# Token-mixing preparations inside the input projections, and head norms with roots on a few columns

## The diff under test

A new class MixIn takes the place of the plain mix projection. It asks for the 27 blocks in another order (forget gates, convolution, queries, values and output gates of the first recurrence, then the second recurrence's low-rank inputs, keys, receptances and values) and gives ScalarE and VectorE, after each block's own work, a step of the convolution, of the first recurrence's gates, or of the token mixing; TensorE does the low-rank product of the decay ahead of block 23. The stage of the convolution, that of the first recurrence's gates and that of the token mixing are gone. The other two low-rank products and the scan of the decays move into the key norm's stage. In the three head norms of a layer and that of the second block, the squares become the stationary operand, so that the sums come out with tokens on partitions, in 24 (16) columns; root and reciprocal are taken there, and TensorE spreads them back by products of a broadcast column with the identity. VectorE then reads the factors from PSUM. In the first recurrence's chunks, differences and products share three buffers in place of two and two.

```diff
+ORDER = [*range(HF, HF + 3), *range(CONV0, CONV0 + 6), *range(HQ, HQ + 3), *range(HI, HG + 3), RWA, RG,
+         *range(RK, RK + 3), *range(RR, RR + 3), *range(RV, RV + 3)]
...
+class MixIn(Project):
+    def __init__(self, phase, io, layer, norm, first_banks):
+        core = phase.core
+        super().__init__(phase, [(io["mix_in"], layer * NT_MIX + tile, KD * P) for tile in ORDER], (0, 1, 2, 3), norm,
+                         tiles_of(core.xa), lambda i: core.big[:, ORDER[i], :], first_banks=first_banks)
+        self.io, self.layer = io, layer
+        u = [core.scr[:, n, :] for n in range(5)]
...
+    def tensor_all(self, pe):
+        ph, core = self.phase, self.core
+        for i in range(self.n):
+            if i >= 4:
+                pe.wait_ge(ph["projected"], self.base + i - 3)
+            else:
+                self.first_banks(pe, i)
+            if i == 23:
+                pe.wait_ge(ph["squashed"], 1)
+                pe.wait_ge(ph["lora"], 16)
+                for m in range(3):
+                    pe.matmul(core.ps[:, 4 + m, :], self.lora_w[half(0), m * P:(m + 1) * P], core.big[half(0), RWA, :],
+                              start=True, stop=True).then_inc(ph["low_rank"], 1)
+            ready = self.norm.ready(pe) if i == 0 else None
+            ph.stream.multiply(pe, self.first + i, KD, self.x, core.ps[:, self.bank(i), :], ready)
+            self.rooted(pe, i)
+    def projected(self, engine, i):
+        engine.wait_ge(self.phase["projected"], self.base + i + 1)
+    def scalar_all(self, act):
+        self.norm.scalar_root(act)
+        link = chain(act, self.phase["step_a"])
+        for i in range(self.n):
+            self.phase.stream.split_hi(act, self.first + i + LEAD)
+            self.scalar_aside(act, i, link)
+    def scalar_aside(self, act, i, link):
+        ph, core = self.phase, self.core
+        if i == 2:
+            act.wait_ge(ph["clipped"], 1)
+            act.activation(self.gates, self.gates, ACT.Exp).then_inc(ph["exp_done"], 1)
+            link(act.activation(self.qe, self.f, ACT.Abs))
...
+        if i >= 18:
+            self.projected(act, i)
+            n, p = i - 18, core.big[:, ORDER[i], :]
+            if n >= 2:
+                act.wait_ge(ph["shifted"], n - 1)
+            act.activation(self.z[:, n % 2, 1:S + 1], p, ACT.Copy, scale=self.vec("mu", ORDER[i] - RR)).then_inc(
+                ph["dimmed"], 1)
+        if i == 21:
+            act.wait_ge(ph["shifted"], 2)
+            act.activation(core.big[half(0), RWA, :], core.big[half(0), RWA, :], ACT.Tanh).then_inc(ph["squashed"], 1)
+            act.activation(core.big[:, RG, :], core.big[:, RG, :], ACT.Sigmoid).then_inc(ph["squashed"], 1)
...
+    def vector_all(self, dve):
+        self.norm.vector_root(dve)
+        link = chain(dve, self.phase["step_v"])
+        for i in range(self.n):
+            self.vector(dve, i)
+            self.phase.stream.split_lo(dve, self.first + i + LEAD)
+            self.vector_aside(dve, i, link)
+        self.with_before(dve, self.n - 1)
+        dve.wait_ge(self.phase["shifted"], 11)
+    def with_before(self, dve, i):
+        ph, p = self.phase, self.core.big[:, ORDER[i], :]
+        n, m = i - 18, ORDER[i] - RR
+        dve.wait_ge(ph["dimmed"], n + 1)
+        if n == 0:
+            dve.wait_ge(ph["zeroed"], 1)
+        dve.scalar_tensor_tensor(p, p, self.mu_rest[:, m:m + 1], self.z[:, n % 2, 0:S], ALU.mult, ALU.add).then_inc(
+            ph["shifted"], 1)
+    def vector_aside(self, dve, i, link):
+        ph, core, p = self.phase, self.core, self.core.big
+        three = lambda a: a.rearrange("p (m t) -> p m t", m=3)
...
+        if i == 4:
+            link(dve.tensor_scalar(self.t2, self.gates, 2.0 ** 40, 60 * math.log(2), ALU.is_ge, ALU.mult))
+            dve.tensor_tensor(self.gates, self.gates, self.ke, ALU.mult).then_inc(ph["ranged"], 1)
+        if i == 5:
+            dve.wait_ge(ph["soft"], 1)
+            link(dve.scalar_tensor_tensor(self.t2, self.f, 0.0, self.t2, ALU.min, ALU.add))
+            link(dve.tensor_tensor(self.t2, self.t2, self.qe, ALU.subtract))
...
+        if i in (9, 10):
+            n = i - 9
+            w = [self.vec("conv_w", 2 * j + n) for j in range(3)]
+            link(dve.tensor_scalar(self.acc[:, n, :], self.z[:, n, 2:S + 2], w[2], self.vec("conv_b", n), ALU.mult, ALU.add))
+            link(dve.scalar_tensor_tensor(self.acc[:, n, :], self.z[:, n, 1:S + 1], w[1], self.acc[:, n, :], ALU.mult, ALU.add))
+            link(dve.scalar_tensor_tensor(self.acc[:, n, :], self.z[:, n, 0:S], w[0], self.acc[:, n, :], ALU.mult, ALU.add))
+        if i == 11:
+            dve.tensor_tensor(p[:, 0:2, :], self.acc, p[:, 0:2, :], ALU.mult).then_inc(ph["conved"], 1)
...
+        if i >= 19:
+            self.with_before(dve, i - 1)
+        if i == 26:
+            dve.wait_ge(ph["opened"], 3)
+            link(dve.tensor_scalar(self.log_w, self.log_w, -DECAY, None, ALU.mult))
...
-def short_conv(core):
...
-    sq, root = three(u[0]), three(u[1])
+    sq, roots = three(u[0]), core.small[:, 64:88]
...
-                pe.matmul(ps[:, m, :], core.c("pair"), sq[:, m, :], start=True, stop=True).then_inc(meant, 1)
+                sums_by_token(pe, core, 0, m, sq[:, m, :]).then_inc(meant, 1)
+            pe.wait_ge(inverted, 1)
+            for m in range(3):
+                spread_to_heads(pe, core, 1 + m, m, roots).then_inc(spread, 1)
...
-            for m in range(3):
-                act.wait_ge(meant, m + 1)
-                act.activation(root[:, m, :], ps[:, m, :], ACT.Sqrt, bias=core.eps(), scale=1.0 / C).then_inc(rooted, 1)
+            act.wait_ge(meant, 3)
+            act.activation(roots, ps[:, 0, 0:24], ACT.Sqrt, bias=core.eps(), scale=1.0 / C).then_inc(rooted, 1)
...
-            for m in range(3):
-                dve.wait_ge(rooted, m + 1)
-                dve.reciprocal(root[:, m, :], root[:, m, :]).then_inc(inverted, 1)
-            for m in range(3):
-                dve.wait_ge(inverted, m + 1)
-                dve.scalar_tensor_tensor(core.y[:, 2 + m, :], o[:, m, :], core.v1("hgrn_norm", m), root[:, m, :],
+            dve.wait_ge(rooted, 1)
+            dve.reciprocal(roots, roots).then_inc(inverted, 1)
+            for m in range(3):
+                dve.wait_ge(spread, m + 1)
+                dve.scalar_tensor_tensor(core.y[:, 2 + m, :], o[:, m, :], core.v1("hgrn_norm", m), ps[:, 1 + m, :],
                                          ALU.mult, ALU.mult).then_inc(scaled, 1)
...
+def sums_by_token(pe, core, bank, m, squares):
+    for q in range(4):
+        at = (4 * m + q) * 2
+        last = pe.matmul(core.ps[:, bank, at:at + 2], squares[:, q * P:(q + 1) * P], core.c("pair")[:, 0:P:C],
+                         start=True, stop=True)
+    return last
+def spread_to_heads(pe, core, bank, m, roots):
+    for q in range(4):
+        for h in range(2):
+            at = (4 * m + q) * 2 + h
+            last = pe.matmul(core.ps[half(h), bank, q * P:(q + 1) * P], roots[:, at:at + 1].to_broadcast([P, C]),
+                             core.c("ident"), start=True, stop=True)
+    return last
...
-            link(dve.tensor_tensor(mixed[:, :, 1:S], p11[:, :, 0:S - 1], p11[:, :, 1:S], ALU.subtract))
-            link(dve.tensor_scalar(mixed[:, :, 0:1], p11[:, :, 0:1], -1.0, None, ALU.mult))
-            for m in reversed(range(11)):
-                dve.scalar_tensor_tensor(p11[:, m, :], mixed[:, m, :], core.v1("mu", m), p11[:, m, :], ALU.mult,
-                                         ALU.add).then_inc(mixed_done, 1)
-            dve.wait_ge(mixed_done, 11)
-            dve.wait_ge(opened, 3)
-            link(dve.tensor_scalar(log_w, log_w, -DECAY, None, ALU.mult))
-            for m in range(3):
-                link(dve.tensor_tensor_scan(three(cum_w)[:, m], core.c("runs"), three(log_w)[:, m], 0.0, ALU.mult,
-                                            ALU.add))
...
-            link(dve.tensor_scalar(norm, norm, 1e-12, None, ALU.max))
-            link(dve.reciprocal(norm, norm))
-            link(dve.tensor_tensor(kk, kk, norm, ALU.mult))
+            link(dve.tensor_scalar(roots, roots, 1e-12, None, ALU.max))
+            dve.reciprocal(roots, roots).then_inc(inverted, 1)
+            dve.wait_ge(spread, 1)
+            link(dve.tensor_tensor(three(kk), three(kk), ps[:, 0:3, :], ALU.mult))
...
+            for m in range(3):
+                pe.matmul(ps[:, m, :], lora_w[half(1), m * P:(m + 1) * P], big[half(1), RWA, :], start=True,
+                          stop=True).then_inc(low_rank, 1)
+            for m in range(3):
+                pe.matmul(ps[:, 3 + m, :], lora_g[:, m * P:(m + 1) * P], big[:, RG, :], start=True,
+                          stop=True).then_inc(low_rank, 1)
             pe.wait_ge(squared, 1)
             for m in range(3):
-                last = pe.matmul(ps[:, m, :], core.c("pair"), three(norm)[:, m], start=True, stop=True)
```

(195 more changed lines are left out.)

120 lines of the change are left out of this document (99 added, 21 removed).

## What the kernel has to compute

```python
p = rmsnorm(h, mix_norm[l]) @ w_mix_in[l]
p_conv, p_hg, p_rw = jnp.split(p, (CONV_PROJ, CONV_PROJ + HG_PROJ), axis=-1)
# convolution over 3 tokens
z = c_gate * x_in;  y_conv = b_gate * (conv(z) + conv_b)
# first recurrence: gates, then 64 x 64 states in chunks of 64 tokens
log_f = jax.nn.log_sigmoid(f_logit) + jnp.log1p(lb * jnp.exp(jnp.minimum(-f_logit, 80.0)))
k = (1.0 - lb) * jax.nn.sigmoid(-f_logit);  q = jax.nn.silu(q)
...
o = o * lax.rsqrt(jnp.mean(o * o, axis=-1, keepdims=True) + EPS)      # per head of 64
o = o * norm_g * jax.nn.silu(g)
# second recurrence: each token mixed with the one before, low-rank gates
pf = pf + (p_prev - pf) * mu
log_w = -0.606531 * jax.nn.sigmoid(w0 + jnp.tanh(wd) @ w2)
a = jax.nn.sigmoid(a0 + ad @ a2);  g = jax.nn.sigmoid(gd) @ g2
kk = kk / jnp.maximum(jnp.sqrt(jnp.sum(kk * kk, axis=-1, keepdims=True)), 1e-12)
...
y = (y - mean) * lax.rsqrt(var + 64e-5) * ln_w + ln_b                 # per head of 64
```

## Where the time went without the edit

| | before |
|---|---|
| median of 3 runs | 3940.17 us (3939.85 to 3941.1) |
| profiled execution, its own time | 3943.98 us |
| its span in the profile | 3942.2 us |
| TensorE matmul busy | 3447.4 us (87%) |
| VectorE busy | 2049.6 us (52%) |
| ScalarE busy | 1211.1 us (31%) |
| mean granted TensorE clock | 0.912 |

### Its profile

How to read it: one execution, slowest core, us unless ns; L and a number is a source line. 1 busy time by engine, 2 the same in 40 slices (tenths; PEclk the granted TensorE clock), 3 DMA queues, 4 the chain that set the end, 5 groups by cost and what they waited for, 6 DMA issues and landing times. The chain is left out here.

```text
span 3942.2 us, 48730 instructions
## 1 busy us (share of the span) xinstructions
PE 3447.4 (87%) x20802; PEld 2819.7 (72%) x20802; DVE 2049.6 (52%) x2787; ACT 1211.1 (31%) x1716; POOL 0.2 (0%) x4
## 2 busy tenths in 40 slices
PE   7999953688999999999944769999999957999998
PEld 6888842577688888888832668788888634868886
DVE  5444348646454445344357555453454487536565
ACT  3223222114332233223132024332232335434343
POOL 0000000000000000000000000000000000000000
PEclk9999977669999999999976569999999868999999
DMA  3322210003223222232200003122222110412222
GB/s 124 102 91 97 96 48 5 1 2 123 70 95 103 91 97 96 97 100 93 96 27 5 2 20 133 58 97 96 96 96 96 49 72 30 133 54 95 95 97 79
DMA packets 78095, 301.65 MB, mean 77 GB/s; under 512 B 8854, under 2 KB 9494, under 8 KB 77240
## 3 DMA queue, kind: packets, MB, share of 16 engines
q1 hardware_dynamic: 77880, 298.53, 22.4%
HBM read 292.47 MB, written 6.03 MB: 76 GB/s over the span
## 5 line engine op out<-in xcount | busy, mean ns | idle before, releaser
L307 DVE TENSOR_TENSOR w_lo<-ring,w_hi 128x1024 fp32r<-128x1024 f32 (+1 forms) x508 | 652.5, 1286 | 533.3 <-ACT w_hi L300 533.2
L319 PE MATMUL ps<-xa_hi,w_hi 128*128 128x512 f32 x1728 | 682.4, 395 | 83.9 <-DVE w_lo L307 82.4
L300 ACT ACTIVATE w_hi<-ring 128x1024 fp32r<-128x1024 f32 (+1 forms) x508 | 555.7, 1099 | 547.9 <-DMA ring<-in_mix_in_dram 203.0
L320 PE MATMUL ps<-xa_lo,w_hi 128*128 128x512 f32 x1728 | 676.6, 392 | 0.0
L321 PE MATMUL ps<-xa_hi,w_lo 128*128 128x512 f32 x1728 | 676.2, 391 | 0.0
L319 PE MATMUL ps<-xb_hi,w_hi 128*128 128x512 f32 x1248 | 487.9, 391 | 0.0
L321 PE MATMUL ps<-xb_hi,w_lo 128*128 128x512 f32 x1248 | 485.6, 389 | 0.0
L320 PE MATMUL ps<-xb_lo,w_hi 128*128 128x512 f32 x1248 | 485.6, 389 | 0.0
L319 PEld LDWEIGHTS ps<-xa_hi,w_hi 128*128 128x128 f32 x1728 | 326.5, 189 | 161.1 <-DVE w_lo L307 85.0
L320 PEld LDWEIGHTS ps<-xa_lo,w_hi 128*128 128x128 f32 x1728 | 327.0, 189 | 68.7 <-issue 1.9
L321 PEld LDWEIGHTS ps<-xa_hi,w_lo 128*128 128x128 f32 x1728 | 326.9, 189 | 68.5
(11 more groups left out here) (341 smaller groups left out, 3795.4 us busy)
## 6 DMA issues: line engine op xcount, KB each, us to landing
ring<-in_ffn_in_dram SPq DMA_DIRECT2D x176, 512.0 KB, 3.2
ring<-in_ffn_out_dram SPq DMA_DIRECT2D x64, 704.0 KB, 4.0
ring<-in_mix_in_dram SPq DMA_DIRECT2D x58, 512.0 KB, 3.2
ring<-in_up_dram SPq DMA_DIRECT2D x44, 512.0 KB, 3.2
ring<-in_w_in_dram SPq DMA_DIRECT2D x22, 512.0 KB, 3.2
ring<-in_down_dram SPq DMA_DIRECT2D x16, 704.0 KB, 4.1
ring<-in_mix_out_dram SPq DMA_DIRECT2D x16, 512.0 KB, 3.2
ring<-in_xk_dram SPq DMA_DIRECT2D x16, 512.0 KB, 3.3
```

Of the source, the lines that this page charges most:

```text
L300: act.activation(core.w_hi[j][:, 0:width], core.ring[j][:, 0:width], ACT.Copy).then_inc(self.halved, 1)
L307: dve.tensor_tensor(core.w_lo[j][:, 0:width], core.ring[j][:, 0:width], core.w_hi[j][:, 0:width].bitcast(F32), ALU.subtract).then_inc(self ...
L319: pe.matmul(out, hi, x_hi, start=(k == 0), stop=False)
L320: pe.matmul(out, hi, x_lo, start=False, stop=False)
```

## Measured

Faster: a run takes 4.0% less time than it did.

The changed kernel takes 3781.95 us (median of 4 runs, 3778.84 to 3784.15) beside 3940.64 us before: a ratio of 0.9596, 95% interval 0.9579 to 0.9612, or 158.7 us less. The profiled execution took 3778.84 us, its span 3776.7 us. TensorE's matmul share rose from 87% to 92%, its mean granted clock from 0.912 to 0.928. Single executions, of the kernel before too, took some 40 us longer than the others of the same kernel; the experiments place this in the second block's attention.

The account below looks back on a forecast made before the run. TensorE was taken to set the pace in the projections, with side work hidden under them. Two layers of 34 + 18 + 13.5 us (131 us) plus 15 us made 146 us less: 3794 us, range 3772 to 3822 us.

Parts of the forecast that it names:

- TensorE would hardly wait in the projections: Mix projections: with three blocks of lead, TensorE should hardly wait for the side work over about 146 us a layer.
- the rival: Mix projections: side work holds up the weights' splitting, 3 us more for each of 54 blocks, about 3956 us; slower: chance 0.025.
- VectorE would be busy 91 of 146 us there: Mix projections of a layer: VectorE, with the moved work added, would be busy some 91 of 146 us.
- the leanest 50 us: Mix projections before the change: a 50 us window with TensorE busy 50.00 us, VectorE 15.14 and ScalarE 6.36.
- the work moved in: Convolution, first recurrence's gates and token mixing: some 47 us of VectorE work would move under the projections.
- 34 us would be gained of the 41 us: Convolution and first recurrence's gates, each layer: 34 of 41 us gained; 4 us stay behind, low-rank product adds about 3.
- 18 us would be gained of the 23 us of token mixing: Token mixing, each layer: 18 of 23 us gained, as the scan of the decays stays.
- The head norms would gain 4.5 us each in the layers and 15 us in the second block: Three head norms a layer gain 4.5 us each, the second block's 15 us, from roots and reciprocals on few columns.
- the price of spreading the factors: Head norms: TensorE spreads factors by 24 float32 products, two passes each at 0.131 us: 6.3 us, more at half clock.
- the forecast's norms: All head norms' forecast gain: 13.5 us in each of two layers and 15 us in the second block.

## Afterwards

### Why the prediction was right, and where a term was off

The main cause of the measured 158.7 us: side work of VectorE and ScalarE (the convolution, the gates, the token mixing) that stood in stages of its own, with TensorE idle or nearly so, now runs inside the input projections, while TensorE multiplies. With the head norms put back as they were, the kernel still took 108.9 us less than the one before. With the side work issued behind the last block instead, 91.1 us were lost (3679.91 against 3588.86 us, both without the second block's attention). Of the 108.9 us, then, some 18 us are not overlap: the change also has fewer stages and lets ScalarE do part of the token mixing. That they bring these 18 us is argued and was not tested. The second cause is the roots on few columns: added alone to the kernel before, they gained 53.6 us by the medians and 49 us by the traces (35.0 us in the two layers and 14 us in the second block).

The points of the forecast of 3794 us (3772 to 3822):

- TensorE would hardly wait in the projections. Right. The last of 27 results left PSUM 2.6 us later than before, no more than the low-rank product that TensorE took on, counted at 3 us. With three blocks of lead the rival, that the side work holds up the weights' splitting by 3 us a block (3956 us), did not come about.
- VectorE would be busy 91 of 146 us there. It is busy 87.43 of 155 us, and that this is near is luck. VectorE's own work in the phase was read from the leanest 50 us, which gives 44 us, and was 52.45 us; the work moved in was counted at 47 us and came to 35 us, in part because the token mixing's wide subtraction of 6.01 us is gone and the scan of the decays went to the key norm's stage.
- 34 us would be gained of the 41 us that the stages of convolution and gates took. 36.1 us were measured, at the start of the stage behind the transposes, so the forecast was 2 us under in each layer. The chunks that follow lost 1.9 us of it, for which the forecast had nothing; why is open.
- 18 us would be gained of the 23 us of token mixing. 18.7 us were measured.
- The head norms would gain 4.5 us each in the layers and 15 us in the second block. This is the mis-sized term. The first layer's norms gained 5.4, 6.3 and 7.2 us, 18.9 us instead of 13.5, by points of the trace that hold a little besides; the kernels with the norms put back or added alone show 17.5 to 17.7 us a layer. The second block's gained 14.0. The step that was off is the price of spreading the factors: 48 passes one after another at 0.131 us, 6.3 us a norm, read from a group of 14 passes in the attention at a granted clock of 1.00. The six spreads took 2.84 to 5.27 us, 26.4 us in all instead of 37.8: that is 11.4 us, as much as the 8 to 11 us by which the layers' norms beat the forecast. Two things hid in the price. Most of the spreading ran at clock 0.50, at which a pass behind a pass took 0.213 us in the attention; 48 of them would have been 10.2 us, an estimate from that figure. But the passes of two heads ran in pairs, side by side, as shown below, and that more than made up for the clock. That the price was off by no more than 1 to 3.5 us a norm is luck too. In two of the three norms VectorE also multiplies the first tile while the rest is still being spread. With the norms put back the kernel took 3833.62 us, 51.7 us more, where the forecast's norms add up to 42 us: the missing 7 to 10 us, by trace and by median, are most of the 12 us by which the forecast was too slow.

The wide reciprocal is worth removing because it costs much more than another pass: 9.78 us for three tiles of 512 columns, 3.26 us each, beside 0.69 us for a multiplication of the same tile. The Trainium skill, VectorE: DVE Perf Modes, section "First, the fixed hardware budget", says that Reciprocal runs as an iterative divide with a repeat count of 8. The traces agree so far that it costs 4.7 times the multiplication; the repeats themselves no run here shows.

### What to carry to other kernels

Where a phase keeps TensorE busy without a gap and leaves the other engines half idle, work that waits for only some of the phase's results can run inside it, if the blocks that it needs come first and enough weights are split ahead (three blocks here; fewer were not tried). Price such a move by the stretch that it empties, less what must still follow the last block. A statistic that is the same over a head should go through root and reciprocal once for each token, not once for each partition, as long as spreading it back costs TensorE less than the wide instruction costs its engine. Where two heads share a tile, spread them in turn: their products then run in pairs, and a price read from passes in a row is too high at the same clock.

### What the runs showed of the hardware

In the second block's attention identical code ran at two clocks. In the changed kernel's profile TensorE had the granted clock 1.00 (2.4 GHz) in a 25 us window there, and in the profile of the kernel with side work behind the blocks 0.50 (1.2 GHz) in three such windows in a row, though it was busy 25.00 of 25 us in each. The kernel before stood between the two, at 0.80 in that window. In the window ahead TensorE had been busy 20.24 of 25 us in the first case and 21.25 in the second, and in the one before that 17.83 and 17.98, at 0.82 in both; nothing in the rows tells why one rose and the other did not. By the two traces this makes 45 us of the total, by the medians with and without this stretch 35 us. An edit far ahead of such a stretch can seem to cost or to gain that much: the side work behind the blocks read as 126.3 us with this stretch and as 91.1 us without it.

Products of two heads ran side by side in the spreading. A head's 64 columns write one half of the PSUM partitions, and the heads come in turn. In the first layer's first spread the records start in pairs, 0.007 us apart (617.218 and 617.225 us), and a pair follows the pair ahead by 0.213 us at clock 0.50; so two passes take the time of one. Windows of the kernel after, first this spread, then that of the second block, whose 128 columns write all partitions, then the last spread of the second layer at clock 1.00:

```profile
617.22:619.50 2.28, 2.28 (x22) 2.28 (x24) 0.26 (x1) 0.00 (x0) 0.00 (x0) 0.50 0.00 0
...
3159.60:3161.60 2.00, 2.00 (x9) 2.00 (x10) 0.00 (x0) 0.00 (x0) 0.00 (x0) 0.50 0.00 0
...
2203.16:2206.00 2.84, 2.84 (x48) 2.60 (x48) 1.49 (x2) 0.00 (x0) 0.00 (x0) 1.00 0.00 0
```

Few columns alone do not do this. In the attention of the kernel with side work behind the blocks, passes of 64 columns that all go to the same half took 0.213 us each at clock 0.50, eight of them 1.97 us:

```profile
3192.50 1.97 PE L2256 MATMUL ps<-scr,big 128*64 128x128 f32 x8
```

At clock 1.00 a pair, or such a single pass, follows the one ahead by 0.109 us.
